# The last gate product on unnormalized rows, their transposes moved into the down projection

### What does this kernel compute?

```python
def _rmsnorm(x, g):
    xf = x.astype(jnp.float32)
    y = xf * lax.rsqrt(jnp.mean(xf * xf, axis=-1, keepdims=True) + EPS)
    return (y * g.astype(jnp.float32)).astype(x.dtype)
...
        h = h + (jax.nn.silu(g_ff) * u_ff) @ w_down[i]        # 256 x 5632 @ 5632 x 2048
        gate = jax.nn.sigmoid(_rmsnorm(h, ple_norm_g[i]) @ w_ple_gate[i])   # 2048 x 2048
        pe = _rmsnorm(p[i] @ w_ple_proj[i], ple_post_g[i])                  # 256 x 256 @ 256 x 2048
        h = h + gate * pe
```

### What does the change do?

The gate product's stationary operand is no longer the normalized `xn` but `h` itself, times the gain per column as before. Rounds 0 to 5 of it are done inside the down projection, two per job, after tiles 2 and 4 of the job that follows the one which completed their columns; rounds 6 and 7 come after the first PP tile. The normalization by VectorE is gone; the roots of the rows, halved by one small ScalarE instruction, are the scale of the tanh. The high and low parts of `p` move to tiles of their own, so that they don't share room with `h`'s.

```diff
--- before.py
+++ after.py
@@ -210,6 +210,7 @@
         FROW = at("ffn_rows", 50528, [P, 3, P])
 
         PIN = at("p_in", 47104, [P, NT, 256])
+        PXH, PXL = at("p_hi", 49152, [P, 512], FR), at("p_lo", 49664, [P, 512], FR)
         PE_ = at("pe", 37888, [P, NT, D])
         PG = at("ple_gain", 35840, [P, D])
         SG = at("sig", 23040, [P, NT, 512])
@@ -490,7 +491,7 @@
             R_IN2: norm_rounds(16),
             R_O2: row_rounds(Y, 64, 0) + row_rounds(Q2, None, 4096),
             R_UP: norm_rounds(32),
-            R_PG: norm_rounds(48, 4096),
+            R_PG: row_rounds(H, 48, 0),
             R_PP: row_rounds(PIN, None, 0),
         }
 
@@ -725,7 +726,7 @@
                     copy(XH[:, place:place + 512], TMP[:, 1, :]).then_inc(xh_ready, 1)
                     return
                 for c0, c1, scale, shift in pieces:
-                    dst, src = XH[:, place + c0:place + c1], round_bank(r)[:, c0:c1]
+                    dst, src = (PXH if first == R_PP else XH)[:, place + c0:place + c1], round_bank(r)[:, c0:c1]
                     if scale is None:
                         ins = copy(dst, src)
                     elif shift is None:
@@ -1097,9 +1098,13 @@
                     one_round(R_PP, 0)
                 if j < J_DN + 3:
                     job_squares(J_DN, JUNK3)(j, back)
+                    if back in (5, 7):
+                        one_round(R_PG, 2 * (j - J_DN) + (back - 5) // 2)
 
             phase(N_DN + 2, N_PP, lambda j: None, later_dn, begin=N_DN + 9)
             job_squares(J_DN, JUNK3)(J_DN + 3, 3)
+            one_round(R_PG, 6)
+            one_round(R_PG, 7)
 
             def out_pp(j):
                 b = banks_of(j)
@@ -1111,15 +1116,17 @@
             phase(N_PP, N_PG, out_pp)
             act.wait_ge(evac, J_PG)
             row_squares(PE_, JUNK, 34).then_inc(sums, 1)
+            act.wait_ge(rstd, 15)
+            own(nc.scalar.activation(ST[:, 42:44], ST[:, 40:42], ACT.Copy, scale=0.5))
 
             def out_pg(j):
                 if j > J_PG:
                     act.wait_ge(evac, j)
                 for t in range(NT):
-                    ins = nc.scalar.activation(SG[:, t, :], banks_of(j)[t][:, :], ACT.Tanh, scale=0.5)
+                    ins = nc.scalar.activation(SG[:, t, :], banks_of(j)[t][:, :], ACT.Tanh, scale=ST[:, 42 + t:43 + t])
                 ins.then_inc(se_exp, 1)
 
-            phase(N_PG, N_END, out_pg, None, R_PG)
+            phase(N_PG, N_END, out_pg)
 
 
 
@@ -1172,8 +1179,9 @@
                     tt_(XL[:, place:place + 512], TMP[:, r % 2, :], XH[:, place:place + 512].bitcast(F32),
                         ALU.subtract).then_inc(xl_ready, 1)
                     return
+                xh, xl = (PXH, PXL) if first == R_PP else (XH, XL)
                 for c0, c1, scale, _ in pieces:
-                    lo_, hi_ = XL[:, place + c0:place + c1], XH[:, place + c0:place + c1].bitcast(F32)
+                    lo_, hi_ = xl[:, place + c0:place + c1], xh[:, place + c0:place + c1].bitcast(F32)
                     src = round_bank(r)[:, c0:c1]
                     if scale is None:
                         ins = tt_(lo_, src, hi_, ALU.subtract)
@@ -1792,14 +1800,13 @@
             def later_dn(j, back):
                 if j == J_DN and back == 3:
                     one_round(R_PP, 0)
+                if j < J_DN + 3 and back in (5, 7):
+                    one_round(R_PG, 2 * (j - J_DN) + (back - 5) // 2)
 
             phase(N_DN + 2, N_PP, add_h(J_DN), later_dn, begin=N_DN + 9)
-
-            def later_pp(j, back):
-                if j == J_PP and back == 3:
-                    normalize(H, 40, 15, XN)
-
-            phase(N_PP, N_PG, None, later_pp)
+            one_round(R_PG, 6)
+            one_round(R_PG, 7)
+            phase(N_PP, N_PG)
 
             def out_pg(j):
 
@@ -1829,7 +1836,7 @@
                 pe.wait_ge(lo_ready, n + 1)
                 body().then_inc(tile_used, 1)
 
-            def token_major(b4, nt, t, k0, last, stride, base, width, slot):
+            def token_major(b4, nt, t, k0, last, stride, base, width, slot, xh=XH, xl=XL):
 
                 for c in range(t):
                     k = k0 + c
@@ -1837,7 +1844,7 @@
                     wl = wlo[:, slot, c * width:(c + 1) * width]
                     for tt in range(nt):
                         o = base + k * stride + tt * P
-                        for i, (x, w) in enumerate(((XL, wh), (XH, wh), (XH, wl))):
+                        for i, (x, w) in enumerate(((xl, wh), (xh, wh), (xh, wl))):
                             ins = mm(b4[tt][:, 0:width], x[:, o:o + P], w, start=k == 0 and i == 0,
                                      stop=k == last and i == 2)
                 return ins
@@ -1869,6 +1876,8 @@
                         one_round(first, r, normalized)
                 if k < len(ROUNDS[first]):
                     pe.wait_ge(xl_ready, first + k + 1)
+
+            PG_ROUND = {N_DN + 22 * (k // 2 + 1) + 3 + 2 * (k % 2): k for k in range(6)}
 
             def jobs(first, j0, tiles, stride, base=0, kinds=None, nts=None, moving=None, normalized=None):
                 n = first
@@ -1907,6 +1916,9 @@
                                          GCOLS[:, k:k + 1].to_broadcast([P, P]), ID[:, :], start=True, stop=True)
                                 if k % 4 == 3:
                                     ins.then_inc(s_gp, 1)
+                        if n in PG_ROUND:
+                            pe.wait_ge(evac, J_DN + 1 + PG_ROUND[n] // 2)
+                            one_round(R_PG, PG_ROUND[n])
                         if n == N_DN + 22:
                             pe.wait_ge(s_p, 16)
                             one_round(R_PP, 0)
@@ -2191,9 +2203,16 @@
             pe.wait_ge(ff_lo, 10)
             jobs(N_DN, J_DN, DN_T, 256, 4096)
             pe.wait_ge(xl_ready, R_PP + 1)
-            jobs(N_PP, J_PP, PP_T, 256, 0)
-            pe.wait_ge(evac, J_PP)
-            jobs(N_PG, J_PG, PG_T, 256, 4096, moving=R_PG, normalized=10)
+            for j in range(4):
+                n = N_PP + j
+                pe.wait_ge(evac, J_PP + j - 1)
+                tile(n, n % RING, lambda: token_major(banks_of(J_PP + j), NT, 2, 0, 1, 256, 0, W, n % RING, PXH, PXL))
+                if j == 0:
+                    pe.wait_ge(evac, J_PP)
+                    one_round(R_PG, 6)
+                    one_round(R_PG, 7)
+            pe.wait_ge(xl_ready, R_PG + 8)
+            jobs(N_PG, J_PG, PG_T, 256)
 
 
 # ---- launch: one core; inputs and outputs as the reference has them ----
```

### What did one profiled run look like?

The page is one execution under the profiler, slowest core; times in us unless marked ns, Lnnn a source line. Parts: engine busy times, 40 slices in busy tenths (PEclk is TensorE's granted clock), DMA queues, the critical chain, the costliest instruction groups (busy, mean ns, idle before and its releaser), DMA issues.

```text
span 2344.0 us, 30014 instructions
## 1 busy us (share of the span) xinstructions
PE 2229.1 (95%) x11342; PEld 1832.4 (78%) x11342; DVE 1414.0 (60%) x2043; ACT 1020.4 (44%) x1525; POOL 111.1 (5%) x108
## 2 busy tenths in 40 slices
PE   5998999998799899999989999999999999999998
PEld 1576888996568788888759888788888888888877
DVE  2248665644745577676566554678777777644455
ACT  3243242334544444555456544444444444434453
POOL 1000000002300021000001000000000000000000
PEclk8999999999999999999989999999999999999999
DMA  9966665443025466656400466465665665666654
GB/s 363 322 221 211 197 199 177 147 133 91 1 88 173 139 189 191 184 184 196 144 1 1 147 193 194 138 194 179 181 197 177 189 185 181 202 197 197 195 162 164
DMA packets 209081, 399.80 MB, mean 171 GB/s; under 512 B 15257, under 2 KB 23965, under 8 KB 208012
## 3 DMA queue, kind: packets, MB, share of 16 engines
q1 hardware_dynamic: 205520, 386.71, 52.2%
q0 software_dynamic: 2160, 7.20, 1.2%
q10 hardware_dynamic: 1292, 4.41, 0.5%
HBM read 395.25 MB, written 3.01 MB: 170 GB/s over the span
## 4 chain that ended last, share of the span: by engine, by line
PE 88%; DVE 6%; ACT 3%; DMA 2%; issue 1%; POOL 0%; SPq 0%; DVEq 0%; ACTq 0%
PE bank L1841 52%; PE bank L1851 18%; PE bank L1853 9%; DMA ada_ring<-in_w_ada 2%; PE bank L1985 1%; PE bank L1934 1%; PE bank L2138 1%; PE bank L1951 1%; PE bank L2151 1%; DVE wlo L1134 1%; PE bank L2031 1%; PE bank L2020 1%; PE bank L1943 0%; DVE st L1338 0%; PE bank L2022 0%
## 5 line engine op out<-in xcount | busy, mean ns | idle before, releaser
L1841 PE MATMUL bank<-whi,xhl 128*128 128x512 f32 (+2 forms) x3808 | 1149.7, 384 | 20.3 <-DVE wlo L1134 9.6
L1134 DVE TENSOR_TENSOR wlo<-raw,whi 128x1024 fp32r<-128x1024 f32 (+2 forms) x649 | 773.2, 1204 | 564.3 <-ACT whi L687 546.4
L687 ACT ACTIVATE whi<-raw 128x1024 fp32r<-128x1024 f32 (+2 forms) x649 | 665.4, 1047 | 736.6 <-PE bank L1841 426.8
L1841 PEld LDWEIGHTS bank<-whi,xhl 128*128 128x128 f32 x3808 | 705.7, 189 | 161.2 <-DVE wlo L1134 12.3
L1841 PE MATMUL bank<-wlo,xhl 128*128 128x512 f32 (+2 forms) x1904 | 728.2, 382 | 0.0
L1851 PE MATMUL bank<-xhl,whi 128*128 128x512 f32 x1792 | 634.9, 399 | 0.3 <-DVE xhl L1181 0.3
L1853 PE MATMUL bank<-xhl,wlo 128*128 128x256 f32 x1792 | 503.7, 281 | 0.0
L1841 PEld LDWEIGHTS bank<-wlo,xhl 128*128 128x128 f32 x1904 | 359.0, 189 | 68.2
L1851 PEld LDWEIGHTS bank<-xhl,whi 128*128 128x128 f32 x1792 | 337.3, 188 | 84.6 <-DVE xhl L1181 0.7
L1853 PEld LDWEIGHTS bank<-xhl,wlo 128*128 128x128 f32 x1792 | 339.0, 189 | 0.0
L778 ACT ACTIVATE probs<-bank,st 128x512 f32<-128x512 f32 (+2 forms) x96 | 48.2, 508 | 67.2 <-DVE st L1344 39.7
(11 more groups left out here) (309 smaller groups left out, 1451.4 us busy)
## 6 DMA issues: line engine op xcount, KB each, us to landing
raw<-in_w_in SPq DMA_DIRECT2D x216, 512.0 KB, 4.3
raw<-in_w_up SPq DMA_DIRECT2D x176, 512.0 KB, 3.6
raw<-in_w_out SPq DMA_DIRECT2D x96, 512.0 KB, 4.6
raw<-in_w_down SPq DMA_DIRECT2D x88, 512.0 KB, 4.7
ada_ring<-in_w_ada SPq DMA_DIRECT2D x64, 512.0 KB, 8.8
gate_w<-in_w_ada SPq DMA_DIRECT2D x32, 512.0 KB, 3.8
raw<-in_w_ple_gate SPq DMA_DIRECT2D x32, 512.0 KB, 4.8
raw<-in_w_in SPq DMA_DIRECT2D x16, 384.0 KB, 3.2
```

Source lines behind the costliest of these rows:

```text
L687: nc.scalar.activation(whi[:, slot, 0:size], raw[:, slot, 0:size], ACT.Copy).then_inc(hi_ready, 1)
L1134: tt_(wlo[:, slot, 0:size], raw[:, slot, 0:size], whi[:, slot, 0:size].bitcast(F32), ALU.subtract).then_inc(lo_ready, 1)
L1841: ins = mm(b4[tt][:, 0:width], x[:, o:o + P], w, start=k == 0 and i == 0, stop=k == last and i == 2)
```

### What were the times without the change?

| what | value |
|---|---|
| time of the profiled execution | 2345.87 us |
| its span | 2344.0 us |
| TensorE busy | 2229.1 us (95%) |
| VectorE busy / ScalarE busy | 1414.0 us (60%) / 1020.4 us (44%) |
| chain that ended last | PE 88%, DVE 6%, ACT 3% |
| L1841 products, out of the chain | 52% of the span |
| L687 high part of a tile, ScalarE, mean | 1047 ns |
| L1134 low part of a tile, VectorE, mean | 1204 ns |
| L694 copy of a bank, ScalarE, mean of the 36 into the px form | 564 ns |
| stretch 2220 to 2240 us, PE busy of 20.00 us | 19.27 us |
| stretch 2240 to 2260 us, PE busy of 20.00 us | 15.16 us, granted clock 0.83 |
| stretch 2260 to 2280 us, PE busy of 20.00 us | 20.00 us, granted clock 1.00 |

### Faster or slower?

The edit hardly moved the run time (-0.17%).

The changed kernel took 2342.61 us (median of 20 runs, 2341.24 to 2347.73) against 2346.93 us (2345.2 to 2351.92) for the kernel before, run beside it: a ratio of 0.9983, 95% interval 0.9976 to 0.999. That is 4.3 us less, 0.17 to 0.18% by the medians.

A forecast was written before the change was run, and what follows sets the result against it. TensorE was taken to bound the down projection and gate product, with one idle time between. Of 8.0 us recoverable, new waits take 0.9 and 2.4, saving 4.7 us: 2342.5 us, range 2338.5 to 2347.

The forecast's parts named there:

- 8.0 us are the most that can come back: Between down projection and gate product: TensorE's 5.57 us idle plus 2.45 us for the slow first gate tile.
- The clock: At the second new wait, about 2.4 us: granted clock stays 1.00, no slow tile after; if it fell, 2345 us.
- A new wait of about 0.9 us ahead of the third small tile: Small projection: rounds 6 and 7 keep ScalarE and VectorE busy before that tile's split; TensorE waits about 0.9 us.
- A new wait of about 2.4 us ahead of the third gate tile: Gate product: ScalarE's copy, squares, roots and that tile's split, some 7.9 us, against 5.5 us of products.
- Six rounds in the down projection cost nothing but their transposes: Down projection: six rounds delay a tile's split by one tile but leave about 2 us of slack; transposes only move.
- The strongest way to slower: Down projection: ScalarE and VectorE split the following tile too late; 2 us per round, 12 in all, 2354 us; slower 0.06.
- The sum, 4.7 us: Whole change: 8.0 us recoverable less new waits of 0.9 and 2.4 us, so 4.7 us saved, 2342.5 us.

### Why was the prediction right?

The main cause: ScalarE squared the rows of the small product in two passes of 2.0 us before it served the first round of the gate product, and TensorE, which had nothing else to do, stood idle for 5.57 us and then ran a tile at the low clock. Together that cost 8.0 us. The change puts the rounds ahead of the squares, so that two gate tiles run beside them; two new, shorter waits cost 3.7 us of the 8.0 again. What shows it: with the squares alone moved later in ScalarE's order, and all else as before, the kernel went from 2347.28 to 2340.72 us, and with the algebra of the change alone (unnormalized rows, the roots as the scale of the tanh, the rounds in their old place) it took 2347.62 us. The change gained 4.3 us, 2346.93 to 2342.61; the forecast was 2342.5. One size was off, the price of a new wait, and is told under the sum.

- *8.0 us are the most that can come back: 5.57 idle and 2.45 for a tile at the low clock.* The total held. Moving the squares alone took TensorE's wait to 1.65 us and the first gate tile from 5.21 to 3.02 us, and the stretch from the start of the down projection to the end shrank by 6.1 us, the sum of these two. The second term is not all clock: that 3.02 us tile ran at a granted clock of 1.00, so the low clock cost 5.21 - 3.02 = 2.2 us, and the other 0.26 us belong to the wait itself.
- *The clock.* The forecast was that a wait of about 2.4 us would keep the upper level. The measured wait of 2.25 us did, at 1.00 in each window. With the squares made twice in the changed kernel the wait was 6.32 us, the granted clock fell to 0.50, and 2.4 us more were lost than the longer wait explains, near the 2.45 us that the forecast put on a fall. Windows that lie wholly in one state show 0.50 or 1.00. The Trainium skill, "TensorE: Matmul & The Clock Gate", Part 1, has two levels of TensorE's clock, 1.2 and 2.4 GHz. The trace agrees.
- *A new wait of about 0.9 us ahead of the third small tile.* It measured 0.79 us, for the low part of the tile, which VectorE made right behind those of the last two rounds.
- *A new wait of about 2.4 us ahead of the third gate tile, for the squares.* It measured 2.25 us. With the squares moved behind two later gate tiles' high parts in the changed kernel it was gone, and the stretch was 2.6 us shorter.
- *Six rounds in the down projection cost nothing but their transposes.* TensorE had no wait there at all. ScalarE did wait for the first of them, 3.75 us, and caught up with two high parts in 2.0 us. The forecast had about 2 us of slack there; behind the second round it measured 2.2 us, from the tile's low part ready to TensorE's start on it.
- *The strongest way to slower, 2 us lost at each of the six rounds,* did not occur: the engines were delayed at a round as that forecast has it, but the slack covered it, and TensorE had no wait in that stage.
- *The sum, 4.7 us.* This is where a size was off. The forecast priced each new wait at its idle time; with the measured idle times that gives 8.0 - 0.8 - 2.25 = 5.0 us, and the stretch shrank by 4.4 us. The missing 0.6 us lie at the waits themselves: in a running stretch products of 0.39 us start 0.227 us apart, a wait breaks this overlap, and the first products behind it start further apart. By the starts of the products the two waits cost 1.07 and 2.59 us, not 0.79 and 2.25, and 8.0 - 1.07 - 2.59 = 4.3 us. The idle times forecast, 0.9 and 2.4 us, were 0.3 us too long together, which hid half of this: part of the nearness is luck. With the waits priced so and taken off, the stretch comes to 349.0 to 349.1 us in all six kernels, the two of the change and the four of the experiments, one trace each: 357.1 - 8.0 before, 352.7 - 3.7 after. So nothing else in the change cost or gave anything that shows. The time, 0.1 us from 2342.5, is also nearer than the runs can tell: those of either kernel spread over 6 us.

The algebra gave nothing by itself. In this program it is what allows the early rounds, as the columns of `h` that a job makes are complete long before the roots of the rows are. And the order of ScalarE alone, a few lines, gave at least as much as the whole change: 6.6 us (2347.28 to 2340.72) against 4.3 us (2346.93 to 2342.61). The intervals of the two ratios overlap, 0.9965 to 0.9983 and 0.9976 to 0.999, but the stretch says the same, 6.1 against 4.4 us less.

### What carries over to other kernels?

When a chain of waits goes through an engine that is busy less than half the time, look at what it does there and who needs it: here 4 us of squares whose sums VectorE used only 28 us later stood in front of 0.8 us of work that TensorE needed at once. Try the order of that engine first, since it is the cheapest edit, and try the parts of a large change one by one. Price a wait of TensorE by the starts of its products, and together with what the clock does after it: 5.57 us of idle time cost 8.0 us here, and 2.25 us, at an unchanged clock, cost 2.6.

### What did the runs show of the hardware?

The clock's fall did not come at a fixed time after TensorE's last instruction. In the kernel before TensorE stopped at 2239.3 us and the window from 2242 to 2244 us already had a mean clock of 0.69; with the squares made twice it stopped at 2249.0 us, and the window from 2252 to 2254 us still had 0.97. The idle times were 5.57 and 6.32 us, and the loss on the products behind them was nearly the same, 2.2 us (a first tile of 5.21 us against 3.02 at the full clock) and 2.4 us.

A tanh whose scale is a column, one value per row, takes longer on ScalarE than one with a constant scale: 684 ns against 595 ns for 128x512 from a bank, in the eight of the gate product. The Trainium skill, "ScalarE: Activation LUTs", section What ACT_TABLE_LOAD costs, says that each operand given as a pointer to one value per partition adds about 93 ns to an instruction with immediate scale and bias. The trace agrees, with 89 ns. It cost nothing here, as VectorE prepares the other factor meanwhile, 1.41 us beside 1.27 us for the two instructions: from TensorE's last product to the end both kernels took 7.1 us (2344.0 - 2336.88 and 2345.0 - 2337.87). The lines of the tanh, before and after:

```profile
L1119 ACT ACTIVATE sig<-bank x8: 591/595/600, 2271.5 to 2337.4; 128x512 f32<-128x512 f32 x8
```

```profile
L1126 ACT ACTIVATE sig<-bank,st x8: 679/684/690, 2272.5 to 2338.5; 128x512 f32<-128x512 f32 x8
```
